# The low halves of the split weights: from two engines to one

### Which function is being tuned?

```python
def conv_glu_ffn(h, w_up, conv_w, conv_b, w_down):
    u = h @ w_up
    u = sum(conv_w[CONV_WIDTH_2 - 1 - k] * causal_shift(u, k) for k in range(CONV_WIDTH_2)) + conv_b
    val, gate = jnp.split(u, 2, axis=-1)
    return (jax.nn.silu(gate) * val) @ w_down
...
for i in range(DEPTH_2):
    ...
    h = h + t.astype(h.dtype)                      # t: the mixer of layer i
    m = memory_cross_attention(rms_norm(h, xa_norm_g[i]), rms_norm(mem, mem_norm_g[i]),
                               xa_wq[i], xa_wkv[i], xa_wo[i])
    h = h + m.astype(h.dtype)
    f = conv_glu_ffn(rms_norm(h, ffn_norm_g[i]), ffn_w_up[i], ffn_conv_w[i], ffn_conv_b[i], ffn_w_down[i])
    h = h + f.astype(h.dtype)
```

### Which lines change?

All low parts are made by VectorE, and the second semaphore goes. GpSimd's list loses its `low_part` and every call of `low_ahead`; the loads, the tables and the products of the recurrence stay in it. VectorE's places for `low_ahead` stay, but each now includes the units with m % 3 of 2.

```diff
@@ semaphores
-        plo = count("pool_low_parts_done")
@@ def low_value(m)
-            return m // 3 + 1 if m % 3 == 2 else m - m // 3 + 1
+            return m + 1
@@ SyncE, ahead of the load into a slot
-                    elif before["m"] % 3 == 2:
-                        sp.wait_ge(plo.sem, low_value(before["m"]))
                     else:
                         sp.wait_ge(lo.sem, low_value(before["m"]))
@@ TensorE, take
-                if m % 3 == 2:
-                    pe.wait_ge(plo.sem, low_value(m))
-                else:
-                    pe.wait_ge(lo.sem, low_value(m))
+                pe.wait_ge(lo.sem, low_value(m))
@@ GpSimd
-            def low_ahead(key):
...
-            def low_part(n):
-                m, src = unit_split(n), units[n]["src"]
-                size = src.shape[1] * src.shape[2]
-                w, p = ring[n % NSLOT][:, 0:size], parts[m % NSPLIT]
-                gp.wait_ge(hi.sem, m + 1)
-                eng.tensor_tensor(p[:, 1, 0:size], w, p[:, 0, 0:size].bitcast(F32), ALU.subtract) \
-                    .then_inc(plo.sem, 1)
...
             def ffn(layer):
                 load_gain(("ffn", layer), A["ffn_norm_g_2"][layer], "xa", layer, "rows", 1)
-                for s in range(KF // 2):
-                    low_ahead(("ffn_g", layer, s))
-                    low_ahead(("ffn_u", layer, s))
...
             def cross(layer):
                 mixed = ("pool_add", layer) if layer % 3 == 0 else ("mix", layer, "rows", 1)
                 load_gain(("xa", layer), A["xa_norm_g_2"][layer], *mixed)
...
-                project("xa_q", layer)
-                project("xa_out", layer)
@@ VectorE, low_ahead
-                    if u["m"] is not None and u["m"] % 3 != 2:
+                    if u["m"] is not None:
                         low_part(low_next[0])
```

More of the change, by code:

```diff
@@ L1050, in _ @@
             gp = Waits(eng)
-            low_next = [0]
-            ada_rest = list(ADA_REST)
-            def low_ahead(key):
[L1056 to L1066, removed]
-            def low_part(n):
-                m, src = unit_split(n), units[n]["src"]
-                size = src.shape[1] * src.shape[2]
-                w, p = ring[n % NSLOT][:, 0:size], parts[m % NSPLIT]
-                gp.wait_ge(hi.sem, m + 1)
-                eng.tensor_tensor(p[:, 1, 0:size], w, p[:, 0, 0:size].bitcast(F32), ALU.subtract) \
-                    .then_inc(plo.sem, 1)
[L1076 to L1079, removed]
             def load(name, dst, src):
@@ L1097, in _ @@
             load("ident", ident, A["consts"][:, 0:P])
-            for v in (0, 1):
-                for h in range(4):
-                    low_ahead(("ada", v, h))
             gp.wait_ge(sums.sem, sums.at("start_rest"))
@@ L1109, in _ @@
             load_norm(0, 0)
[L1110 to L1113, removed]
             def moe(layer):
-                key = ("moe", layer)
-                ada_more(4)
                 load_norm(layer, 1, "ln%d" % (2 * layer), "done")
@@ L1226, in _ @@
                 if layer % 3 == 0:
-                    project("xa_k", layer, units_=[0, 1])
                     load_gain(("pool_scale", layer), A["pool_scale_2"][layer // 3], "mix", layer, "rows", 1)
[L1229 to L1236, removed]
+                elif layer % 3 == 2:
                     recurrence(layer)
```

### What does the profiler show before the change?

The page is one execution under the profiler, slowest core; times in us unless marked ns, Lnnn a source line. Parts: engine busy times, 40 slices in busy tenths (PEclk is TensorE's granted clock), DMA queues, the critical chain, the costliest instruction groups (busy, mean ns, idle before and its releaser), DMA issues.

```text
span 3795.5 us, 47724 instructions
## 1 busy us (share of the span) xinstructions
PE 3307.0 (87%) x20372; PEld 2907.9 (77%) x20372; DVE 1802.9 (48%) x2428; ACT 1350.7 (36%) x1507; POOL 770.0 (20%) x311
## 2 busy tenths in 40 slices
PE   8898899999978789999968899778974687997898
PEld 6666499999967578999967898677962366886797
DVE  2232343333352353444464554534659953665365
ACT  0111133333422234434433554644540014443454
POOL 0000012222211012222221222111214421222122
PEclk9999999999989789999989999889986899998999
DMA  8343645656544354555534455143540133454353
GB/s 285 134 144 122 199 144 181 209 183 206 188 145 133 100 170 164 177 190 180 191 117 139 157 182 181 48 143 112 178 150 12 56 97 136 156 178 139 117 178 117
DMA packets 423093, 572.85 MB, mean 151 GB/s; under 512 B 9024, under 2 KB 363344, under 8 KB 422752
## 3 DMA queue, kind: packets, MB, share of 16 engines
q1 hardware_dynamic: 416928, 547.39, 43.6%
q0 software_dynamic: 5952, 22.39, 1.6%
HBM read 568.70 MB, written 1.05 MB: 150 GB/s over the span
## 4 chain that ended last, share of the span: by engine, by line
PE 72%; DVE 14%; ACT 5%; issue 5%; DMA 1%; POOL 1%; DVEq 0%; ACTq 0%; POOLq 0%
PE bank L481 18%; PE bank L482 18%; PE bank L483 18%; PE bank L484 14%; DVE ARENA L1799 5%; PE bank L534 4%; DVE ARENA L1811 3%; ACT parts L1281 2%; PE bank L489 2%; ACT ARENA L1289 1%; DVE X L1811 1%; DVE ARENA_R L1811 1%; DVE ARENA L1833 1%; POOL parts L1073 1%; ACT ARENA_R L1289 1%
## 5 line engine op out<-in xcount | busy, mean ns | idle before, releaser
L481 PE MATMUL bank<-ARENA_R,parts 128*128 128x256 f32 x4160 | 1181.3, 284 | 63.8 <-DVE ARENA_R L1811 28.1
L1073 POOL TENSOR_TENSOR parts<-ring,parts 128x2048 fp32r<-128x2048 f32 x137 | 636.7, 4647 | 2685.1 <-ACT parts L1281 2685.1
L482 PE MATMUL bank<-ARENA_R,parts 128*128 128x256 f32 x4160 | 1174.8, 282 | 0.0
L483 PE MATMUL bank<-ARENA_R,parts 128*128 128x256 f32 x4160 | 1174.3, 282 | 0.0
L1786 DVE TENSOR_TENSOR parts<-ring,parts 128x2048 fp32r<-128x2048 f32 x275 | 671.4, 2447 | 859.2 <-ACT parts L1281 859.2
L1281 ACT CAST parts<-ring 128x2048 fp32r<-128x2048 f32 x412 | 779.2, 1901 | 363.2 <-PE bank L483 330.4
L481 PEld LDWEIGHTS bank<-ARENA_R,parts 128*128 128x128 f32 x4160 | 790.8, 190 | 73.5 <-DVE ARENA_R L1811 30.8
L482 PEld LDWEIGHTS bank<-ARENA_R,parts 128*128 128x128 f32 x4160 | 790.9, 190 | 2.7
L483 PEld LDWEIGHTS bank<-ARENA_R,parts 128*128 128x128 f32 x4160 | 790.4, 190 | 0.0
L481 PE MATMUL bank<-parts,ARENA_R 128*128 128x512 f32 x1216 | 484.7, 399 | 14.2 <-DVE ARENA_R L1811 10.7
L482 PE MATMUL bank<-parts,ARENA_R 128*128 128x512 f32 x1216 | 480.9, 396 | 0.0
(11 more groups left out here) (145 smaller groups left out, 2437.8 us busy)
## 6 DMA issues: line engine op xcount, KB each, us to landing
ring<-in_ffn_w_up SPq DMA_DIRECT2D x88, 1024.0 KB, 5.2
ring<-in_moe_w_gate SPq DMA_DIRECT2D x64, 1024.0 KB, 5.6
ring<-in_moe_w_up SPq DMA_DIRECT2D x64, 1024.0 KB, 5.4
ring<-in_moe_w_down SPq DMA_DIRECT2D x64, 1024.0 KB, 5.1
ring<-in_w_ada SPq DMA_DIRECT2D x56, 1024.0 KB, 5.2
ring<-in_ffn_w_down SPq DMA_DIRECT2D x44, 1024.0 KB, 5.0
ring<-in_xa_wkv SPq DMA_DIRECT2D x32, 1024.0 KB, 5.4
ring<-in_a_w_in SPq DMA_DIRECT2D x16, 1024.0 KB, 5.5
```

What stands on the lines that cost most here:

```text
L481: eng.matmul(o, l.hi, r.hi, start=start, stop=False)
L482: eng.matmul(o, l.hi, r.lo, start=False, stop=False)
L483: return eng.matmul(o, l.lo, r.hi, start=False, stop=stop)
L1073: eng.tensor_tensor(p[:, 1, 0:size], w, p[:, 0, 0:size].bitcast(F32), ALU.subtract) \
```

### How fast was the old version?

| | before |
|---|---|
| median of three runs, us | 3802.76 |
| profiled execution, its own time, us | 3797.29 |
| its span in the trace, us | 3795.5 |
| granted TensorE clock, mean over the span | 0.932 |
| PE / VectorE / ScalarE / GpSimd busy, us | 3307.0 / 1802.9 / 1350.7 / 770.0 |
| low parts on VectorE | 275, 671.4 us; one takes 2.293 us (median; 2.280 to 5.217) |
| low parts on GpSimd | 137, 636.7 us; one takes 4.611 us (median; 4.501 to 5.941) |
| VectorE busy in the S5 recurrence (2820 to 3090 us) | 237.2 of 270 us |
| high parts on ScalarE | 412, 779.2 us |
| VectorE's idle time ahead of the feed-forward norms, ended by the load of their gain | 8.0 us |
| chain that ended last | PE 72%, VectorE 14%, ScalarE 5%, issue 5%, DMA 1%, GpSimd 1% |

### What did the forecast say?

It took TensorE, busy 3307 of 3796 us, to bound the stages with split units. 3803 - 12 - 8 + 6 gave near 3789, and returning stretched VectorE work made it 3787 us, range 3768 to 3806.

### Did it help?

The kernel now needs 0.82% less time.

The kernel now takes 3769.35 us (median; 3767.79 to 3772.84) against 3800.8 us before (3798.57 to 3803.48): ratio 0.9918, 95% interval 0.9901 to 0.9935. It is 31 us faster.

The account below looks back on a forecast made before the run.

Parts of the forecast that it names:

- The third feed-forward would give 12 us: Third feed-forward: a 5.00 us VectorE low part returns to 2.29; 1.1 us in each of 11 steps, 12 us.
- Ending the second low part 2.15 us sooner: Third feed-forward: both parts in turn on VectorE end at about 3294.7, not 3296.85, off a loop of 17.9 us.
- The gain loads behind GpSimd's low parts would give 8 us: Feed-forwards: the gain's load can start early, so VectorE's two waits for it, 8 us together, go.
- The S5 recurrence would lose up to 6 us: S5 recurrence: VectorE is busy 88% of the time; two or three more low parts there cost up to 6 us.
- Some of the stretched VectorE work elsewhere comes back too: Outside the other terms: some stretched VectorE work comes back, taking the sum from near 3789 to 3787 us.
- the 15.0 us that TensorE waited for GpSimd's low parts: Whole trace: TensorE's wait for GpSimd's low parts; the gain limited to places where GpSimd's part stands on the path.
- The way to a slower kernel: Stage borders and attention: if 16 of about 40 low parts cost 2.29 us each, about 3824 us; slower: 0.18.
- the 2070 forecast: Whole kernel: VectorE's busy time goes from 1803 to about 2070 us, with 314 us of added work.

### Why was the prediction right, and where it was wrong?

It forecast 3787 us, in 3768 to 3806, a gain of 16; the kernel took 3769.35, a gain of 31, and 1.4 us inside the lower end of the range. That it is inside owes something to luck: two terms were too large, a loss of 6 us did not come, and the last term was too small by some 15 us. The main cause: in the kernel before, VectorE's instructions that read only SBUF stood still while GpSimd made a low part (83 of them, 104.9 us), and some of these lay on the path of the second block; without those passes the time goes. 35 such passes put back with nobody waiting for them made the changed kernel 79 us slower.

- **The third feed-forward would give 12 us, as VectorE's 5.00 us low part there falls back to 2.29.** Right in mechanism and nearly in size: its steady steps fell from 150.4 to 141.3 us, 9.1 us, and the step of three units from 17.9 to 17.0. The term was too large since eight steps had a low part stretched to some 5.0 us, and not the eleven of the forecast. With GpSimd still making as many parts there, but of the units with m % 3 of 1, the steps took 141.2 us too: it was the meeting of the two engines, and not the length of GpSimd's part, of which the chain of the kernel before holds none in these steps. Ending the second low part 2.15 us sooner was the forecast; it was 2.3.
- **The gain loads behind GpSimd's low parts would give 8 us.** Right in mechanism, too large: issuing that load earlier, and nothing else, gave 5.4 us (ratio 0.9986, interval 0.9977 to 0.9995). The 8.0 us that VectorE waited for it do go, but the transposes come 4.0 and 3.8 us sooner and part of that is lost again behind them.
- **The S5 recurrence would lose up to 6 us to "two or three more low parts there".** Wrong: no unit is split there at all, as the buffers of the parts are the scratch of the recurrence. The window of the recurrence has the same VectorE time before

```profile
2824.00:3090.00 266.00, 150.87 (x637) 85.98 (x638) 235.68 (x352) 27.78 (x53) 108.81 (x128) 0.76 0.10 33
```

and after:

```profile
2815.40:3081.80 266.40, 152.24 (x638) 86.69 (x638) 235.68 (x352) 27.79 (x53) 109.48 (x129) 0.76 0.11 35
```

- **"Some of the stretched VectorE work elsewhere comes back too", put at 2 us.** This is the step that missed most. By its own sum (1803 + 314 - 2070) VectorE's stretched work was put at 47 us, which is about what its low parts alone lost (42); it was 105, since products, norms and splits stood still as well. Those at stage borders lie on the path: one split stood still for 4.05 us ahead of the second cross attention, and that border became 4.3 us shorter; an instruction of the last pooling's norm stood still for 1.6 us, and TensorE started 2.2 us sooner behind it. With the steady steps (9.1) and the gain loads (5.4) taken off, some 17 of the 31 us are left; the two traces, whose spans differ by 24.5 us, place only some 10 of them. Nor were the 15.0 us that TensorE waited for GpSimd's low parts, which the forecast started from, a bound on the gain.
- **The way to a slower kernel: low parts at stage borders now stand in VectorE's list ahead of its norms and evictions, 2.29 us each.** They do stand there (one at 3413.59 us runs in a pause ahead of the last pooling's norm), but the borders became shorter, as the stalls went. VectorE is busy for 2006 us and not the 2070 forecast, for the same reason.

The Trainium skill, SBUF — State Buffer, section "Who interferes with whom", says that VectorE and GpSimd share one pair of SBUF ports as an exclusive lock, so that a VectorE instruction with two SBUF inputs fully blocks against a GpSimd instruction that reads SBUF, and whoever issues first has the pair for its whole length. The traces agree on both sides: in the kernel before, a 0.49 us instruction took 4.54 us behind a pass that began 0.28 us earlier, and with the 35 passes put back, one of them took 6.71 us behind a VectorE low part that began 0.05 us earlier.

What stays open: where some 7 of the 17 us went, which the two traces do not show, and how the rest is split between borders where VectorE stood still and starts of a stage where TensorE waited for the length of GpSimd's part itself. In the traces the starts of the first and the third feed-forward give 2.9 us (1.3 of it lost again) and 2.3 us, the difference between 4.6 and 2.3 us. No run had these alone.

### What carries over to other kernels?

Work given to GpSimd is not free for VectorE. In the kernel before, every VectorE instruction that read only SBUF and began while GpSimd made a low part stood still until that was done, and the profile books that as busy time. Look for one instruction kind with two lengths, put its long records beside GpSimd's passes, and then ask which of them lie on the path: moved by one unit, or left in stages where TensorE has work in store, the same passes cost little or nothing. Loads issued from GpSimd's list wait behind its passes too, 4.5 us twice here.

### What did the runs show that was not expected?

- The engine that loses shows a long record and no idle time: low parts of 5.00 and 6.70 us, a pass of 6.71 us. The busy sums thus hide the loss; VectorE's 1802.9 us before held 105 us of standing still behind low parts.
- An instruction as small as 128x2 on one SBUF tensor, with constants as its other operands, was held too (0.17 us became 1.79 us at 3436.99, ending 0.03 us after the pass of 3434.13 to 3438.75).
- Passes that met 48 VectorE instructions in the expert stages (36.8 us of stalls) cost 2.3 us by the medians, 3771.63 for 3769.35, with the intervals of the two ratios overlapping.
- The change leaves such stalls in the S5 recurrence, where GpSimd still makes products. In the timeline after, two VectorE products by themselves, two beside GpSimd's, and GpSimd's two:

```profile
2885.91 1.42 DVE L1691 TENSOR_TENSOR ARENA<-ARENA 128x512 f32<-128x512 f32 x2
...
2893.45 3.35 DVE L1691 TENSOR_TENSOR ARENA<-ARENA 128x512 f32<-128x512 f32 x2
...
2893.03 3.23 POOL L1110 TENSOR_TENSOR ARENA<-ARENA 128x512 f32<-128x512 f32 x2 [10.67 <-DVE ARENA L1725]
```

  In all, 74 VectorE instructions there are longer than by themselves, by some 51 us before and after alike, and the two beside GpSimd's here lie on the chain that ended last. No run took GpSimd's products away.
